# Overflow tiles of a mixture of experts: next weights by GpSimd with a row bound; the last stage's additions partly on GpSimd

## The diff under test

The weights of the next overflow tile are no longer loaded by SyncE with a register's expert number, but by GpSimd with indirect transfers: each partition reads its row of 8 KB by an index in `w_row`, and rows at or beyond 16 x 128 are skipped by the bound. For tiles that don't exist the expert number is 16, so all their rows lie beyond it. For this the down weights are laid out with two neighbouring rows in a partition, and the transposes of the hidden values follow. In the last stage the additions to `x` of the first three tiles move to GpSimd, the scale of tile 1 moves from ScalarE to VectorE, and the last tile is finished and stored in two halves.

```diff
--- before.py
+++ after.py
@@ -55,6 +55,7 @@
 N_OV = 10
 NTILE = NE + N_OV
 Q1 = NE // 2
+N_POOL_ADD = 3
 N_LIST1 = NTILE + 2 - NE + NTILE + 2
 SETS = 3
 
@@ -222,7 +223,8 @@
     shs, cb = small("shs", [2, 20]), small("cb", [2, 20])
     gates = small("gates", [2, TT])
     idx, tile_e = small("idx", [NTILE + 2], i32), small("tile_e", [NTILE + 2], i32)
-    idxc = [small(f"idxc{q}", [1], i32) for q in range(2)]
+    idxc = [small(f"idxc{q}", [1], i32) for q in range(3)]
+    w_row = small("w_row", [N_OV + 1], i32)
     warm = small("warm", [1])
     npi, zero_i, ahead = small("npi", [1], i32), small("zero_i", [1], i32), small("ahead", [8], i32)
     assert place[0] <= 229344, place[0]
@@ -269,16 +271,15 @@
     wo_hi, wo_lo, wo_used, mo_ps, x2_made = sems(
         "wo_hi wo_lo wo_used mo_ps x2_made")
     h2_gain, h2_made, x2T_ps, x2T_made, lg_ps, wrc_step = sems("h2_gain h2_made x2T_ps x2T_made lg_ps wrc_step")
-    gsub_made, gexp_made, A_made, rank_ps, gates_made, hot_made, idx_ps, idx_made, np_made, iota_in, xg_clear, destc_made = sems(
-        "gsub_made gexp_made A_made rank_ps gates_made hot_made idx_ps idx_made np_made iota_in xg_clear destc_made")
+    gsub_made, gexp_made, A_made, rank_ps, gates_made, hot_made, idx_ps, idx_made, np_made, iota_in, xg_clear, destc_made, wrow_made, next_gu_in, next_d_in = sems(
+        "gsub_made gexp_made A_made rank_ps gates_made hot_made idx_ps idx_made np_made iota_in xg_clear destc_made wrow_made next_gu_in next_d_in")
     m_in = [sem(f"m_in{n}") for n in range(3 * SETS)]
     hid_made = [sem(f"hid_made{s}") for s in range(SETS)]
     xg_in = [sem(f"xg_in{q}") for q in range(2)]
     y_sent = [sem(f"y_sent{q}") for q in range(2)]
     g_hi, u_hi, gu_split, dh_made, dl_made, xt_ps, xt_hi, xt_lo, gu_ps, sg_made, ht_ps, ht_hi, ht_lo, dn_ps, ys_made, idxc_made = sems(
         "g_hi u_hi gu_split dh_made dl_made xt_ps xt_hi xt_lo gu_ps sg_made ht_ps ht_hi ht_lo dn_ps ys_made idxc_made")
-    ya_in = [sem(f"ya_in{t}") for t in range(TT)]
-    ya_scaled, x3_made, yo_made = sems("ya_scaled x3_made yo_made")
+    ya_scaled, yg_made, x3_pool, x3_made, yo_made = sems("ya_scaled yg_made x3_pool x3_made yo_made")
 
 
     wa = w_ada[0].rearrange("(k p) n -> p k n", p=P)
@@ -286,7 +287,8 @@
     wo = w_out[0].rearrange("(k p) n -> p k n", p=P)
     w_g = moe_w_gate[0].rearrange("e (p k) n -> p e k n", p=P)
     w_u = moe_w_up[0].rearrange("e (p k) n -> p e k n", p=P)
-    w_d = moe_w_down[0].rearrange("e (f p) n -> p e f n", p=P)
+    w_d = moe_w_down[0].rearrange("e (p f) n -> p e f n", p=P)
+    w_rows = [w[0].rearrange("e (p k) n -> (e p) (k n)", p=P) for w in (moe_w_gate, moe_w_up, moe_w_down)]
     vector_rows = ((ROW_C, c.rearrange("a (r p) -> (a r) p", p=P)),
                    (ROW_C + 8, c_ctx.rearrange("(r p) -> r p", p=P)),
                    (ROW_NMIX, norm_mix.rearrange("a (r p) -> (a r) p", p=P)),
@@ -508,24 +510,20 @@
         for cnd in range(2):
             sp.dma_start(g2t[:, cnd, :], row[cnd, 3].partition_broadcast(P)).then_inc(g1_in, 16)
 
-        with sp.Fori(0, extra) as r:
-            e = sp.value_load(tile_e[0:1, bass.ds(r + (NE + 1), 1)], min_val=0, max_val=NE - 1)
-            sp.wait_ge(hid_made[NE % SETS], r + (NE // SETS + 1))
-            load_weights(sp, e, NE % SETS, 0)
-            load_weights(sp, e, NE % SETS, 1)
-            sp.wait_ge(dl_made, r + (NE + 1))
-            load_weights(sp, e, NE % SETS, 2)
         sp.wait_ge(y_sent[1], 16 * Q1)
         sp.wait_ge(y_sent[0], extra * 16 + 16 * Q1)
         for t in range(TT):
             for a, y in ((0, ya), (1, yb)):
-                sp.dma_start(y[t][:, :], y_rows[a * TOK + t * P:a * TOK + (t + 1) * P, :]).then_inc(ya_in[t], 16)
-
+                sp.dma_start(y[t][:, :], y_rows[a * TOK + t * P:a * TOK + (t + 1) * P, :]).then_inc(tile_moved[t], 16)
+
+        for t in range(LT):
+            sp.wait_ge(yo_made, t + 1)
+            sp.dma_start(y_sample[0, t * P:(t + 1) * P, :], yb[t][:, :]).then_inc(tile_moved[t], 16)
+        for h in range(2):
+            sp.wait_ge(yo_made, LT + h + 1)
+            sp.dma_start(y_prompt[0, :, h * D // 2:(h + 1) * D // 2], yb[LT][:, h * D // 2:(h + 1) * D // 2]).then_inc(tile_moved[LT], 16)
         for t in range(TT):
-            sp.wait_ge(yo_made, t + 1)
-            sp.dma_start(y_sample[0, t * P:(t + 1) * P, :] if t < LT else y_prompt[0], yb[t][:, :]).then_inc(tile_moved[t], 16)
-        for t in range(TT):
-            sp.wait_ge(tile_moved[t], 48)
+            sp.wait_ge(tile_moved[t], 80 if t < LT else 96)
         sp.wait_ge(rows_sent, 64)
         sp.wait_ge(out_sent, 32)
 
@@ -886,7 +884,7 @@
             if not isinstance(i, int) or i >= 1:
                 pe.wait_ge(ht_lo, i)
             for f in range(2):
-                tr = pe.transpose(bank(4, f * P, (f + 1) * P), hid[:, f * P:(f + 1) * P], ident[:, :])
+                tr = pe.transpose(bank(4, f * P, (f + 1) * P), hid[:, :].rearrange("p (c f) -> p f c", f=2)[:, f], ident[:, :])
             tr.then_inc(ht_ps, 1)
 
         def down(i):
@@ -1208,13 +1206,19 @@
         def gate_up_hi(i, u):
 
             q, s = hi_set(i), raw_set(i)
-            act.wait_ge(m_in[3 * s + u], 16 * set_count(i))
+            if isinstance(i, int):
+                act.wait_ge(m_in[3 * s + u], 16 * set_count(i))
+            else:
+                act.wait_ge(next_gu_in, i * 32 - 32 * NE)
             act.activation(gu_hi[q][:, :, u * FF:(u + 1) * FF], m_raw[3 * s + u][:, :].rearrange("p (k n) -> p k n", k=KB),
                            ACT.Copy).then_inc((g_hi, u_hi)[u], 1)
 
         def down_hi(i):
             q, s = hi_set(i), raw_set(i)
-            act.wait_ge(m_in[3 * s + 2], 16 * set_count(i))
+            if isinstance(i, int):
+                act.wait_ge(m_in[3 * s + 2], 16 * set_count(i))
+            else:
+                act.wait_ge(next_d_in, i * 16 - 16 * NE)
             act.activation(d_hi[q][:, :, :].rearrange("p f n -> p (f n)"), m_raw[3 * s + 2][:, :], ACT.Copy).then_inc(dh_made, 1)
 
         gate_up_hi(0, 0)
@@ -1285,18 +1289,21 @@
         act.wait_ge(gates_made, 1)
 
         def scale_first(t):
-            act.wait_ge(ya_in[t], 32)
+            act.wait_ge(tile_moved[t], 64)
             act.activation(ya[t][:, :], ya[t][:, :], ACT.Copy, scale=gates[:, 0, t:t + 1]).then_inc(ya_scaled, 1)
 
         def roots(n, b):
             act.wait_ge(var_made, 4 + n)
             act.activation(rs_x[:, 3 * n:b], var_x[:, 3 * n:b], ACT.Sqrt).then_inc(rs_raw, 1)
 
-        scale_first(1)
+        scale_first(2)
         for t in range(TT):
-            if t + 2 < TT:
-                scale_first(t + 2)
-            act.wait_ge(x3_made, t + 1)
+            if t + 3 < TT:
+                scale_first(t + 3)
+            if t < N_POOL_ADD:
+                act.wait_ge(x3_pool, t + 1)
+            else:
+                act.wait_ge(x3_made, t - N_POOL_ADD + 1)
             if t >= 2:
                 act.wait_ge(sq_made, 3 * TT + t - 1)
             act.activation(ysq[t % 2][:, :], x[:, t, :], ACT.Square, accum_out=ss[:, t:t + 1]).then_inc(sq_made, 1)
@@ -1392,7 +1399,20 @@
 
         pool.wait_ge(np_made, 1)
         extra = pool.value_load(npi[0:1, 0:1], min_val=1, max_val=N_OV)
+        s = NE % SETS
+
+        def next_weights(m):
+            pool.indirect_dma_start(m_raw[3 * s + m][:, :], None, w_rows[m], bass.IndirectOffsetOnAxis(ap=idxc[2][:, 0:1], axis=0),
+                                    bounds_check=NE * P - 1, oob_is_err=False).then_inc(next_gu_in if m < 2 else next_d_in, 16)
+
         with pool.Fori(0, extra) as r:
+            pool.wait_ge(hid_made[s], r + (NE // SETS + 1))
+            pool.tensor_tensor(ahead[:, 1:2], zero_i[:, 0:1], zero_i[:, 0:1], ADD)
+            pool.tensor_copy(idxc[2][:, :], w_row[:, bass.ds(r + 1, 1)]).then_inc(wrow_made, 1)
+            pool.wait_ge(wrow_made, r + 1)
+            pool.tensor_tensor(ahead[:, 0:1], zero_i[:, 0:1], zero_i[:, 0:1], ADD)
+            next_weights(0)
+            next_weights(1)
             pool.wait_ge(xt_ps, r + (NE + 2))
             pool.tensor_tensor(ahead[:, 6:7], zero_i[:, 0:1], zero_i[:, 0:1], ADD)
             pool.tensor_copy(idxc[1][:, :], idx[:, bass.ds(r + (NE + 2), 1)]).then_inc(idxc_made, 1)
@@ -1400,6 +1420,9 @@
             pool.tensor_tensor(ahead[:, 7:8], zero_i[:, 0:1], zero_i[:, 0:1], ADD)
             pool.indirect_dma_start(xg[0][:, :], None, h2_rows, bass.IndirectOffsetOnAxis(ap=idxc[1][:, 0:1], axis=0),
                                     bounds_check=TOK - 1, oob_is_err=False).then_inc(xg_in[0], 16)
+            pool.wait_ge(dl_made, r + (NE + 1))
+            pool.tensor_tensor(ahead[:, 2:3], zero_i[:, 0:1], zero_i[:, 0:1], ADD)
+            next_weights(2)
             pool.wait_ge(ys_made, r + (NE + 1))
             pool.tensor_tensor(ahead[:, 5:6], zero_i[:, 0:1], zero_i[:, 0:1], ADD)
             pool.tensor_copy(idxc[0][:, :], dest[:, bass.ds(r + NE, 1)]).then_inc(destc_made, 1)
```

(30 more changed lines are left out.)

## What the kernel has to compute

```python
hffn = rms_norm(x, p['norm_ffn'][l]) * (1 + sc2) + sh2
x = x + g2 * hier_moe(hffn, l, p)
...
hid = jax.nn.silu(jnp.einsum('td,edf->tef', x, p['moe_w_gate'][l])) * jnp.einsum('td,edf->tef', x, p['moe_w_up'][l])
out = jnp.einsum('tef,efd->td', hid * gates[:, :, None].astype(hid.dtype), p['moe_w_down'][l])
...
return rms_norm(x, p['final_norm']), ks, vs
```

## Where the time went without the edit

| | before |
|---|---|
| timed, median of 3 | 705.51 us |
| profiled execution, span | 703.9 us |
| PE busy | 607.1 us (86%) |
| DVE busy | 532.2 us (76%) |
| ACT busy | 336.6 us (48%) |
| POOL busy | 140.8 us (20%) |
| chain that ended last | PE 46%, DVE 30%, DMA 16% |
| DVE finishing one tile of `yb` (L1990), mean | 1281 ns |
| DVE idle before combining tile 1, waiting for ACT's scale (L1289) | 1.5 us |
| DMA issue to landing, 512 KB store `out_dram<-yb`, median | 2.7 us |
| last stage: first `y` load issued, end of the span | 666.17 us, 703.9 us |

### One profiled run, no edit

How to read it: one execution, slowest core, us unless ns; L and a number is a source line. 1 busy time by engine, 2 the same in 40 slices (tenths; PEclk the granted TensorE clock), 3 DMA queues, 4 the chain that set the end, 5 groups by cost and what they waited for, 6 DMA issues and landing times.

```text
span 703.9 us, 8280 instructions
## 1 busy us (share of the span) xinstructions
PE 607.1 (86%) x3212; PEld 484.9 (69%) x3212; DVE 532.2 (76%) x670; ACT 336.6 (48%) x449; POOL 140.8 (20%) x96
## 2 busy tenths in 40 slices
PE   0889999999999979999999999934999999999540
PEld 0369778899887656556678888824888887878430
DVE  1583599999999776998964520698999988888487
ACT  5143124331113644566645311363588887777542
POOL 0002000005994000000222342011132312222300
PEclk9889999999999979999999999975999999999965
DMA  7963855565002100000334500098799999997663
GB/s 293 411 254 118 324 180 180 182 201 196 29 1 86 60 1 0 0 1 1 121 139 164 157 1 1 0 356 289 286 391 396 381 367 356 380 348 278 230 276 149
DMA packets 44190, 133.44 MB, mean 190 GB/s; under 512 B 9328, under 2 KB 18132, under 8 KB 36472
## 3 DMA queue, kind: packets, MB, share of 16 engines
q1 hardware_dynamic: 36552, 121.49, 46.1%
q0 software_dynamic: 5184, 10.50, 3.9%
q10 hardware_dynamic: 2416, 0.92, 0.5%
HBM read 126.96 MB, written 14.32 MB: 201 GB/s over the span
## 4 chain that ended last, share of the span: by engine, by line
PE 46%; DVE 30%; DMA 16%; ACT 2%; issue 2%; SPq 1%; POOL 0%; ACTq 0%; DVEq 0%; POOLq 0%
DVE cy L1492 10%; DMA m_raw<-in_moe_w_down_dram 10%; PE ps L577 7%; PE ps L579 7%; PE ps L578 7%; DMA raw<-in_w_ada_dram 4%; PE ps L877 2%; PE ps L880 2%; PE ps L879 2%; PE ps L741 2%; DVE w_lo L1450 2%; PE ps L559 2%; DMA yb<-y_rows 1%; PE ps L867 1%; DVE dn L1634 1%
## 5 line engine op out<-in xcount | busy, mean ns | idle before, releaser
L1492 DVE SCALAR_TENSOR_TENSOR cy<-cu,tapw,cy 128x655 f32<-128x655 f32 x120 | 114.7, 956 | 3.5
L1910 DVE TENSOR_TENSOR gu_lo<-m_raw,gu_hi 128x2048 fp32r<-128x2048 f32 x36 | 82.2, 2289 | 9.3 <-ACT gu_hi L1212 7.8
L1212 ACT ACTIVATE gu_hi<-m_raw 128x2048 fp32r<-128x2048 f32 x36 | 68.9, 1918 | 19.0 <-DMA m_raw<-in_moe_w_gate_dram 10.0
L877 PE MATMUL ps<-gu_hi,xt_h 128*128 128x512 f32 x144 | 60.0, 416 | 7.6 <-DVE gu_lo L1910 7.6
L1363 POOL TENSOR_TENSOR w_lo<-raw,w_hi 128x2048 fp32r<-128x2048 f32 x7 | 32.7, 4676 | 165.6 <-ACT w_hi L1141 165.6
L879 PEld LDWEIGHTS ps<-gu_lo,xt_h 128*128 128x128 f32 x288 | 55.8, 194 | 12.5
L880 PE MATMUL ps<-gu_hi,xt_l 128*128 128x512 f32 x144 | 58.1, 404 | 0.0
L879 PE MATMUL ps<-gu_lo,xt_h 128*128 128x256 f32 x288 | 57.9, 283 | 0.0
L577 PE MATMUL ps<-w_hi,mix 128*128 128x512 f32 x140 | 54.9, 392 | 0.0
L579 PE MATMUL ps<-w_hi,mix 128*128 128x512 f32 x140 | 54.5, 389 | 0.0
L578 PE MATMUL ps<-w_lo,mix 128*128 128x512 f32 x140 | 54.5, 389 | 0.0
(11 more groups left out here) (358 smaller groups left out, 1456.8 us busy)
## 6 DMA issues: line engine op xcount, KB each, us to landing
raw<-in_w_ada_dram SPq DMA_DIRECT2D x24, 1024.0 KB, 7.1
m_raw<-in_moe_w_gate_dram SPq DMA_DIRECT2D x18, 1024.0 KB, 9.9
m_raw<-in_moe_w_up_dram SPq DMA_DIRECT2D x18, 1024.0 KB, 13.2
m_raw<-in_moe_w_down_dram SPq DMA_DIRECT2D x18, 1024.0 KB, 15.0
raw<-in_w_in_dram SPq DMA_DIRECT2D x11, 1024.0 KB, 7.1
raw<-in_w_out_dram SPq DMA_DIRECT2D x8, 1024.0 KB, 5.5
h_rows<-h2k SPq DMA_DIRECT2D x5, 512.0 KB, 11.1
ya<-y_rows SPq DMA_DIRECT2D x5, 512.0 KB, 7.6
```

Source lines behind the costliest of these rows:

```text
L877: pe.matmul(out, xt_h[q][:, k, :], gu_hi[q][:, k, :], start=(k == 0), stop=False)
L1212: act.activation(gu_hi[q][:, :, u * FF:(u + 1) * FF], m_raw[3 * s + u][:, :].rearrange("p (k n) -> p k n", k=KB), ACT.Copy).then_inc((g_hi ...
L1492: ins = dve.scalar_tensor_tensor(out=cy[:, blk, :], in0=cu[:, blk, i:i + CY], scalar=w, in1=cy[:, blk, :], op0=MUL, op1=ADD)
L1910: dve.tensor_tensor(gu_lo[s][u][:, :, :], m_raw[3 * s + u][:, :].rearrange("p (k n) -> p k n", k=KB), gu_hi[q][:, :, u * FF:(u + 1) * FF]. ...
```

## Timing with the edit

The kernel now needs 1.4% more time.

The changed kernel took 715.26 us (median of 6 runs, 712.37 to 717.29), the kernel before 705.11 us beside it (703.71 to 708.28): a ratio of 1.014, 95% interval 1.011 to 1.017. The profiled execution has a span of 710.3 us. That is only 6.4 us more than before, because everything up to the last tile with tokens, tile 16, took 3.5 us less in this execution; so the two traces are compared from a mark on: the start of the hidden values of tile 16, VectorE's last `hid<-sg,ps`, at 653.37 us before and at 649.84 us after. Tile 16 is the only tile of the loop here, and tile 17 behind it doesn't exist.

A forecast was written before the change was run, and what follows sets the result against it. Last-stage loads wait for the scatter, then VectorE's combining bounds the kernel. The y loads' 4 us delay is given back there; halves (0.5 us) and down weights (1 us) make 1.5 us less: 704.0 us, range 700.8 to 708.5 us.

The forecast's parts named there:

- the scale's move: Last stage, tile 1: a scale of 0.75 us comes to VectorE, its 1.5 us wait for ScalarE's scale goes.
- How many bytes go, and what bounds the end: Overflow loop runs once; unused tile 17's 3 MB vanish; last-stage loads wait for the scatter, landing about 2.7 us after start.
- The three added transfers: Ahead of the scatter: about 1.6 us each, less 1 us of waiting; scatter from 662.85 to about 667.5 us.
- the doubling: GpSimd's transfers ahead of the scatter: 8 KB rows might take twice as long as 4 KB rows, three times 1.07 us more.
- The small operations between them: GpSimd's copy and spacing operations ahead of the scatter, counted inside about 1.6 us between one indirect transfer's end and the next's.
- The last stage: VectorE's combining 4 us less, GpSimd's additions hidden behind the next combination; gives back what the scatter costs.
- Contention: Last stage: GpSimd's additions might hold VectorE up by 2 us in all; with the doubled row cost, 709.2 us.
- The halves: End of the last stage: the last result in halves saves about 0.5 us.
- The down weights in rows of 8 KB: During the experts: down weights contiguous, 8 KB per partition, counted as 1 us saved, as DMA and TensorE are near full.

## Afterwards

### Why the prediction was wrong

The time is 715.26 us, 10 us more than before; the prediction said 704.0 us, with 708.5 us as its upper bound. The main cause is that GpSimd and VectorE shut each other out: an operation of one that meets a running one of the other waits until that has ended, and the sum priced both sides as if they ran alone. Of the 9.9 us by which the traced end got longer, 6.8 us went when the small GpSimd operations were put early and the additions back on VectorE, so that they met VectorE's no more; the timed median fell by only 3.4 us with the same edits, from 715.26 to 711.84 us. The rest of the loss is the added transfers, 3.8 us and priced roughly right, less 0.7 us that the scale's move won.

**How many bytes go, and what bounds the end.** The prediction said that the loop runs once, that the 3 MB for a tile that doesn't exist vanish, and that the last scatter holds up the last stage. All three hold: in the traces the loop's scatter and the three transfers of weights come once, and the first load of the expert results (`y`) comes when that scatter has landed. With the change the DMA share between the start of the hidden values of tile 16 and the first load of `y` fell from 0.75 to 0.06, and that stretch still got longer, from 12.80 to 21.26 us. Without the weight loads beside it the scatter landed 2.6 us after its start instead of 3.3 us; the prediction had estimated 2.7 us.

**The three added transfers.** They were put at 1.6 us each, less 1 us of slack, and said to bring the scatter from 662.85 to 667.5 us. That sum doesn't come out: its terms make 3.8 us, and the step is 4.65 us. Nor do the times given for the gather, from the end of one transfer at 658.46 us to the end of the next at 660.67 us, make 1.6 us; they make 2.2 us. The size was about right all the same, in part by luck: with the small operations put early, the scatter started 3.6 us later than before (13.12 instead of 9.48 us after the hidden values of tile 16). A transfer of weight rows of 8 KB took GpSimd 1.01 to 1.06 us, the same as the gather with rows of 4 KB, so the doubling that the prediction named as its strongest danger didn't come. But all these rows were skipped; what the issue costs when 8 KB rows are really moved, no run shows. Nor did skipping make them free: the whole issue is paid for transfers that move no byte.

**The small operations between them: a step that failed.** The prediction had the operations on one number per partition inside its 1.6 us for each transfer, at the 0.2 us each that they had taken before. Ahead of the scatter they took 1.84, 2.25 and 2.13 us. They had moved in time: with the transfers in front, they now came while VectorE subtracted the parts of tile 17's weights, and each ended within 0.1 us of the end of one subtraction of 2.28 us. The same could be read in the kernel before, whose last small GpSimd operation took 2.10 us and ended 0.04 us after a subtraction. With the same operations put ahead of the gather, the copy took 0.19 us, the `y` loads started 4.7 us earlier and the end stage was 4.0 to 4.3 us shorter. Of the 8.5 us lost ahead of the `y` loads these are 4.7 us, and the transfers, with what came with them, 3.8 us. The Trainium skill, "SBUF — State Buffer", section "SBUF: two separate sides", tells this rule: VectorE's second port pair is GpSimd's only one, and of a GpSimd operation that reads SBUF and a VectorE operation with two SBUF inputs, whichever starts first keeps it for the whole instruction. By that rule the three operations wait for one subtraction each, and the trace agrees: 6.2 us for three operations instead of 0.6 us.

**The last stage: the overlap that failed.** The prediction took 4 us off VectorE: three additions of 1.22 us less, one scale of 0.75 us more, 1.5 us of waiting gone (these terms make 4.4 us). The scale's move did about what was said: with the additions on VectorE the combinations took 20.3 us instead of 21.1 us. The additions did leave, and GpSimd did one alone in 2.33 us, as forecast; but they were not hidden. Where they overlapped VectorE, its operations took 2.52, 3.26 and 3.25 us instead of 0.75, 1.23 and 1.23 us: 5.8 us lost for 3.7 us gained. The combinations of the changed kernel took 22.9 us. With the additions back on VectorE, the stage from the first `y` load to the end was 2.1 us shorter; with the last stage's part of the change alone in the old kernel it was 2.0 us longer (39.73 instead of 37.73 us). Contention was named as a danger of 2 us and left out of the sum, though the addition of a tile is released just as VectorE goes on with the next one: in all five traces with additions on GpSimd, each of the three held up one VectorE operation, by 1.0 to 2.2 us.

**The halves.** Set at 0.5 us, they gave nothing: from the end of VectorE's last operation to the end of the span it was 3.34 us, before 3.38 us. VectorE has to finish both halves before the last store either way, and a store of 256 KB took as long to land (2.7 us, median) as one of 512 KB.

**The down weights in rows of 8 KB.** Set at 1 us, too: from the first to the last hidden values the experts' tiles took 153.6 us instead of 153.8 us in the first pair of traces, and between 153.6 and 154.6 us over all six traces with the new layout. No gain can be told from that spread.

In sum: 3.8 us for the transfers and 4.7 us for the small operations ahead of the `y` loads, and 1.5 us in the last stage (2.1 us lost by the additions, 0.7 us won by the rest) make the 9.9 us of the traces, but for rounding, against a timed difference of 10.15 us. Of the 11.3 us between forecast and result, the last stage with its halves is the largest term, at about 6 us (4.5 us less forecast, 1.5 us more measured); the small operations are 4.7 us and the experts' weights about 1 us.

What stays open: the kernel with the small operations put early was timed only 2.1 us below the changed one, beside it, though its end stage is 4.0 us shorter. The part up to tile 16 spreads by 5 us from one execution to the next, but that hardly covers it: in 14 executions with these operations early it is, by an estimate from their spans, about 2.6 us longer on average than in 16 executions without. No run shows where these microseconds go.

### What to carry to other kernels

Work moved to GpSimd is priced with what VectorE does at that moment, not with its duration from a quiet stretch: list, for each moved operation, which VectorE operations it can meet, and count for whoever comes second the rest of the one that runs. Here these were the operations with two inputs and also the scale with one input, which took 2.52 us instead of 0.75 us. A copy of one number waits like a big addition, and in a chain of small GpSimd operations between indirect transfers each can wait anew. Fetching the row numbers before VectorE's work began took 4 us off the stage, though only 1.1 and 2.1 us off the timed medians, so time the whole kernel too. Taking 3 MB off a stage that waited for issues let the scatter land 0.7 us sooner; issuing the three transfers by GpSimd made it start 3.6 us later even with the row numbers fetched early.

### What the runs showed of the hardware

- The shutting out goes both ways and takes whoever comes second. GpSimd's additions of 2.33 us took 3.31 us where they met a running scalar_tensor_tensor of VectorE; VectorE's multiplication, come second, took 3.26 us instead of 1.23 us. In a second run of the changed kernel an addition started 0.17 us after the start of VectorE's scale, an operation with one input, and took 2.78 us; the scalar_tensor_tensor behind the scale then took 3.25 us instead of 1.28 us. Here are that addition and the two operations, from the timeline of that run (start, duration, engine, line):

```profile
684.45 2.78 POOL L1435 TENSOR_TENSOR x<-x,ya 128x1024 f32<-128x1024 f32 x1 [10.11 <-DVE ya L2006]
...
684.28 0.75 DVE L2002 TENSOR_SCALAR ya<-ya,gates 128x1024 f32<-128x1024 f32 x1
685.06 3.25 DVE L2005 SCALAR_TENSOR_TENSOR ya<-yb,gates,ya 128x1024 f32<-128x1024 f32 x1
```

- Issuing an indirect transfer can be held too: the scatter's issue took 1.90 us beside VectorE's subtractions in all three traces with the small operations put early, 1.03 us without, while the one before it, which had started 0.04 us after the first subtraction, took 1.00 us. Why one was held and the other not, no run shows.
- Indirect transfers whose rows are all beyond the bound still took GpSimd 1.01 to 1.06 us each.
